# A narrow product dropped from a stream of matmuls, and the feed states laid out with a gap

## Chip, cores and metric

One Trainium2 chip, and one of its cores. The metric is the device time of one execution in microseconds (us). The kernel before takes 2060.71 us (median of three runs).

## What is computed

Two transformer blocks of different kinds, each two layers deep, over 256 tokens of width 1024, all in float32. What the change touches is the feed-forward part of each layer ("feed"), four of them in a run:

```python
def conv_gated_ffn(x, w_up, conv_w, conv_b, w_down):      # block one, both layers
    h = x @ w_up
    h = lax.conv_general_dilated(h, conv_w[:, None, :], ...) + conv_b
    gate, val = jnp.split(h, 2, axis=-1)
    return (jax.nn.silu(gate) * val) @ w_down

    gt, up = jnp.split(h @ w_ffn_in[l], 2, axis=-1)       # block two, both layers
    x = x + (jax.nn.silu(gt) * up) @ w_ffn_out[l]
```

The hidden width is 2816. The hidden state, `silu(gate) * val`, is what this document calls the feed state.

## The kernel before

**Three products for one.** Every float32 factor is split into a high part (rounded to the type fp32r) and a low part (what is left). `passes` (lines 146 to 148) makes three fp32r matmuls for each product: high by high, one with a low part, the other with the other low part. Each is one weight load (the stationary operand, 128x128) and one stream of the moving operand.

**The stream of weights.** All weights of the program go through one `Stream`, cut into 600 halves of 1024 columns (4096 bytes in each partition). For a half, SP loads it (line 334), ACT makes the high part (L345), POOL makes the low part (L354), and TensorE uses both. High and low parts stand in four slots each (`w_hi`, `w_lo`). A `Unit` is a run of halves that makes one result. Units come in three layouts:

- "features": the weights are stationary, the activations `x` move, 256 columns. A half has 24 such matmuls.
- "tokens": the activations are stationary, the weights move, 512 columns. A half has 12.
- a tuple, here called held: the same roles as "tokens", with the result held in `y` over many units. This is the layout of the products by `w_down` and `w_ffn_out`. One unit has two halves, j = 0 and j = 1, and each half takes one of the two blocks of 128 rows (k-blocks) of a feed state.

**A feed.** The hidden width is worked in eleven pieces of 256. For piece i there are two feature units (gate and value, two halves each, 48 matmuls a unit), and one held unit (`add_down`, 24 matmuls), which comes one piece later. So the order on TensorE in the middle of a feed is: held unit of piece i-1, gate unit i+1, value unit i+1, held unit of piece i, and so on. The order is that of the list `units`; nothing else sets it. After a held unit comes a feature unit 9 + 8 times in the two layers of block one, and as often in block two, 34 in all. At the end of a block's second layer three held units stand in a row, and no feature unit of the feed follows them.

**The narrow product.** Lines 400 and 401 put one more matmul into 34 places: where a feature unit follows a held one, and has nothing of its own to wait for, TensorE first multiplies a 128x128 block of `x` by itself into the result bank. The next matmul starts that bank anew, so the value is used nowhere.

```python
if part == 0 and j == 0 and u.ready is None and h and isinstance(self.halves[h - 1][2].layout, tuple):
    pe.matmul(u.out[:, 0:P], u.x[0][:, 0, 0:P], u.x[0][:, 0, 0:P], start=True, stop=True)
```

**The feed states and where things stand.** ACT writes the high part of a feed state (`hid_hi`, L869 in block one, L1486 in block two), DVE the low part (`hid_lo`, L911 and L1491), each for two k-blocks at once. There are three pairs of blocks in turn, `[P, 6, T]`, each block 1024 bytes in a partition, one right behind the other. The start of a tile in its partition, modulo 256, follows from the order in which the program takes its memory (`Area`):

| tile | start modulo 256 | against the weights |
|---|---|---|
| `w_hi`, `w_lo`, every half and every 128-column block of them | 32 | 0 |
| `x_hi`, `x_lo` (what moves in the feature units) | 224 | 64 below |
| `hid_hi`, `hid_lo`, both k-blocks, both blocks of the program | 32 | 0 |
| `merged_hi`, `merged_lo`, `mem_hi`, `mem_lo` (stationary in other units of this form) | 224 | 64 below |

Of the kernel before, what the change touches and what calls it, by code (L numbers as in the profile page):

```python
# [21 lines left out]
F32 = mybir.dt.float32  # L22
F32R = mybir.dt.float32r
I32 = mybir.dt.int32
ALU = mybir.AluOpType
ACT = mybir.ActivationFunctionType
AX_X = mybir.AxisListType.X

P = 128
T = 256  # L30
# [21 lines left out]
SBUF_END = 229344  # L52
# [91 lines left out]
def passes(pe, out, lhs, rhs, start, stop, skip=False):  # L144

    pe.matmul(out, lhs[0], rhs[0], start=start, stop=False, skip_group_check=skip)  # L146
    pe.matmul(out, lhs[0], rhs[1], start=False, stop=False, skip_group_check=skip)  # L147
    return pe.matmul(out, lhs[1], rhs[0], start=False, stop=stop, skip_group_check=skip)  # L148
# [131 lines left out]
        return Area(self.nc, self.at, self.end)  # L280


def banks(nc, name, first, count=1):

    with ExitStack() as stack:
        if first:
            stack.enter_context(nc.psum_tensor(f"{name}_below", [P, first * HALF], F32))
        t = stack.enter_context(nc.psum_tensor(name, [P, count * HALF], F32))
    return t
# [11 lines left out]
class Stream:  # L301
# [82 lines left out]
    def pe(self, pe, pos):  # L384

        sig = self.sig
        for p in range(self.at_pe, min(pos, len(self.parts))):
            h, part = self.parts[p]
            n, i, u, j = self.halves[h]
            if part == 0:  # L390
                if ("pe", h) in self.hooks:
                    self.hooks["pe", h](pe)
                if j == 0:
                    for key in u.need:
                        pe.wait_ge(*sig.at(*key))
                pe.wait_ge(*sig.at("low", h))
            hi, lo = self.hi[:, h % HALVES, :], self.lo[:, h % HALVES, :]
            if u.layout == "features":
                w = [v.rearrange("p (k c) -> p k c", k=KD) for v in (hi, lo)]
                if part == 0 and j == 0 and u.ready is None and h and isinstance(self.halves[h - 1][2].layout, tuple):  # L400
                    pe.matmul(u.out[:, 0:P], u.x[0][:, 0, 0:P], u.x[0][:, 0, 0:P], start=True, stop=True)
                for k in range(4 * part, 4 * part + 4):
                    if u.ready is not None and j == 0:
                        u.ready(pe, k)
                    mm = passes(pe, u.out[:, j * T:(j + 1) * T], [v[:, k, :] for v in w], [v[:, k, :] for v in u.x],
                                k == 0, k == KD - 1)
            elif u.layout == "tokens":
                w = [v.rearrange("p (k c) -> p k c", k=2) for v in (hi, lo)]
                k = 2 * j + part
                for tt in range(TT):  # L410
                    mm = passes(pe, u.out[tt], [v[:, k, tt * P:(tt + 1) * P] for v in u.x], [v[:, part, :] for v in w],
                                k == 0, k == KD - 1)
            else:
                k, last = u.layout
                if u.ready is not None:
                    u.ready(pe, j, part)
                tt = part
                for half in range(2):
                    c = slice(half * HALF, (half + 1) * HALF)
                    mm = passes(pe, u.out[tt][:, c], [v[:, j, tt * P:(tt + 1) * P] for v in u.x], [hi[:, c], lo[:, c]],  # L420
                                k == 0 and j == 0, last and j == 1)
                    if last and j == 1 and not (tt == TT - 1 and half == 1):
                        mm.then_inc(*sig.up("summed", u.more, tt, half))
            if part == 1:
                mm.then_inc(*sig.up("product", h))
        self.at_pe = max(self.at_pe, pos)
# [410 lines left out]
class Feed1:  # L837


    def __init__(self, net, l):  # L840
        self.net, self.l = net, l
        sig, chunk, m = net.sig, net.chunk1, net.mem1
# [6 lines left out]
        def conv_unit(n, i, val):  # L849
# [2 lines left out]
            c0 = 2 * i + (22 if val else 0)  # L852
            view = bank[:, :].rearrange("p (i t) -> p i t", i=2)
            g, hid = m["gates"][:, i % 2, :, :], m["hid"][:, i % 2, :, :]
            hs = [v[:, 2 * (i % 3):2 * (i % 3) + 2, :] for v in net.hs1]

            def late(act, n):
                i, val = n // 2, n % 2
                if not val:
                    if i >= 2:  # L860
                        act.wait_ge(*sig.at("hid", l, i - 2))
                    act.wait_ge(*sig.at("tapped", l, n))
                    act.activation(m["gates"][:, i % 2, :, :], m["conv"][:, n % 3, :, :], ACT.Silu
                                   ).then_inc(*sig.up("silu", l, i))
                else:
                    act.wait_ge(*sig.at("hid", l, i))
                    if i >= 3:
                        act.wait_ge(*sig.at("product", self.down[i - 3].last))
                    act.activation(net.hs1[0][:, 2 * (i % 3):2 * (i % 3) + 2, :], m["hid"][:, i % 2, :, :], ACT.Copy  # L869
                                   ).then_inc(*sig.up("hid_high", l, i))  # L870

            def act(act):
# [12 lines left out]
            def dve(dve):  # L885
# [10 lines left out]
                if val:  # L896
                    dve.wait_ge(*sig.at("silu", l, i))
                    dve.wait_ge(*sig.at("tapped", l, n))
                    if i >= 2:
# [4 lines left out]
            u = Unit([(chunk(l, f"{'val' if val else 'up'}{i}"), 2)], "features", net.xs, bank, need,  # L904
                     ready=ready if n == 0 else None, act=act, dve=dve)
            return u

        def low(i):
            def dve(dve):
                dve.wait_ge(*sig.at("hid_high", l, i))  # L910
                dve.tensor_tensor(net.hs1[1][:, 2 * (i % 3):2 * (i % 3) + 2, :], m["hid"][:, i % 2, :, :],  # L911
                                   net.hs1[0][:, 2 * (i % 3):2 * (i % 3) + 2, :].bitcast(F32), ALU.subtract
                                   ).then_inc(*sig.up("hid_low", l, i))
            return dve

# [19 lines left out]

    def add_down(self, i):
        net, l = self.net, self.l
        u = Unit([(net.chunk1(l, f"down{i}"), 2)], (2 * i, i == 10), [v[:, 2 * (i % 3):2 * (i % 3) + 2, :] for v in net.hs1],
                 [net.y[:, tt * D:(tt + 1) * D] for tt in range(TT)],
                 [("hid_low", l, i)] + (list(net.down_need(l)) if i == 0 else []), more=("down", l))  # L940
        self.down.append(u)
        return u
# [530 lines left out]
class Feed2:  # L1473


    def __init__(self, net, l):
        self.net, self.l = net, l
        sig, chunk, m = net.sig, net.chunk2, net.mem2
# [3 lines left out]
        def high(act, i):  # L1482
            act.wait_ge(*sig.at("hid", "second", l, i))
            if i >= 3:
                act.wait_ge(*sig.at("product", self.down[i - 3].last))
            act.activation(net.hs2[0][:, 2 * (i % 3):2 * (i % 3) + 2, :], m["hid"][:, i % 2, :, :], ACT.Copy  # L1486
                           ).then_inc(*sig.up("hid_high", "second", l, i))

        def low(dve, i):
            dve.wait_ge(*sig.at("hid_high", "second", l, i))  # L1490
            dve.tensor_tensor(net.hs2[1][:, 2 * (i % 3):2 * (i % 3) + 2, :], m["hid"][:, i % 2, :, :],  # L1491
                              net.hs2[0][:, 2 * (i % 3):2 * (i % 3) + 2, :].bitcast(F32), ALU.subtract
                              ).then_inc(*sig.up("hid_low", "second", l, i))

        def gate_unit(i):
# [46 lines left out]

    def add_down(self, i):
        net, l = self.net, self.l
        u = Unit([(net.chunk2(l, f"fout{i}"), 2)], (2 * i, i == 10), [v[:, 2 * (i % 3):2 * (i % 3) + 2, :] for v in net.hs2],
                 [net.y[:, tt * D:(tt + 1) * D] for tt in range(TT)], [("hid_low", "second", l, i)], more=("fout", l))
        self.down.append(u)
        return u
# [1101 lines left out]
class Net:  # L2650
# [47 lines left out]
    def first_memory(self, area):  # L2698
        nc = self.nc
# [9 lines left out]
        mixer, feed = area.rest(), area.rest()  # L2709
# [21 lines left out]
        self.par = mixer.take("par1_sb", [P, DEPTH, NPC1])  # L2731
        self.ys = [v[:, :, :] for v in ys]
        m["conv"], m["gates"], m["hid"] = (feed.take(n, [P, c, 2, T]) for n, c in (("conv", 3), ("gates", 2), ("hid", 2)))
        self.hs1 = [feed.take(f"hid_{n}", [P, 6, T], F32R)[:, :, :] for n in ("hi", "lo")]
        self.rot1 = [banks(nc, "rot0", 2), banks(nc, "rot1", 3)]
        self.spread1 = banks(nc, "spread", 0, 2)
        s0, s1, s2 = banks(nc, "s0", 2), banks(nc, "s1", 0, 2), banks(nc, "s2", 3)
# [6 lines left out]
    def second_memory(self, area):  # L2744
        nc = self.nc
        self.mem2 = m = {}
        self.tables = area.take("tables", [P, 4, T])
        start = area.at + 192

        def place(name, at, shape, dt=F32):  # L2750
            return Area(nc, start + 1024 * at, SBUF_END).take(name, shape, dt)
# [38 lines left out]
        m["mv"], m["mn"] = place("mv2", 78, [P, TT, D])[:, :, :], pair("mem", 16)  # L2790
        m["ms"] = pair("merged", 0)
        m["gates"], m["hid"] = place("gates2", 48, [P, 2, 2, T]), place("hid2", 52, [P, 2, 2, T])
        self.hs2 = [Area(nc, start + 64 + 1024 * (56 + 6 * i), SBUF_END).take(f"hid2_{n}", [P, 6, T], F32R)[:, :, :] for i, n in enumerate(("hi", "lo"))]
        self.xn2 = place("xn2", 32, [P, TT, D])
        m["gain"] = place("final_gain", 16, [P, D])
        rest = Area(nc, start + 1024 * 109, SBUF_END)
# [183 lines left out]
```

## Time and profile before

| what | value |
|---|---|
| three runs | 2062.12, 2058.79, 2060.71 us; median 2060.71 |
| the profiled execution | 2059.68 us |
| its span, first to last instruction | 2057.9 us |
| TensorE's granted clock, mean | 0.997 |
| busy: TensorE (PE) / weight loads (PEld) / POOL / ACT / DVE | 2004.3 / 1863.2 / 1500.7 / 1074.8 / 866.8 us |

The profiled execution is 1.03 us below the median, and 1.78 us of it lie outside the span. The times of single instructions are read from a timeline of TensorE. One row of it is one matmul: its start in us from the span's start, its length, the line, and what it writes and reads. Lengths overlap, since the tail of one matmul runs beside the next. What a matmul costs is therefore the step from its start to the next one's start. A row has hundredths of a us, so a step is worked out from the first and the last row of many.

### The profile page before, as it was taken

The page shows a single profiled execution, that of the slowest core. Times are in us where ns is not written, and L with a number is a line of the kernel's source. Part 1 is how long each engine was busy: PE and PEld are TensorE (multiplying, and loading weights), DVE is VectorE, ACT ScalarE, POOL GpSimd, SP SyncE. Part 2 cuts the span into 40 slices and gives each one's busy share as a digit, 9 for nine tenths or more (in the row PEclk, how much of TensorE's full clock was granted, in tenths as well). Part 3 has the DMA queues.
Part 4 walks back from the last instruction along what each step waited for, and adds up shares of the span by engine and source line. Part 5 has one row for each costly group of instructions (what it writes and reads, how often), then busy time and mean ns, then how long its engine had stood idle before and what let it go on. Part 6 is the DMA issues. An engine that isn't in the chain of part 4 may idle for free.

```text
span 2057.9 us, 38626 instructions
## 1 busy us (share of the span) xinstructions
PE 2004.3 (97%) x16645; PEld 1863.2 (91%) x16645; DVE 866.8 (42%) x1482; ACT 1074.8 (52%) x1537; POOL 1500.7 (73%) x630
## 2 busy tenths in 40 slices
PE   7999998999998999999999999999999999999998
PEld 6888997888988999999999899989999999998998
DVE  5443237356446558465112311255484751132112
ACT  5555555555556654266445544475532664445444
POOL 6679988679976645466778788865454677787886
PEclk9999999999999999999999999999999999999999
DMA  8435553435553423235445455543232444455553
GB/s 343 150 141 205 191 189 140 149 129 198 186 174 124 144 83 128 100 127 181 146 165 201 164 195 195 194 144 125 103 124 97 151 162 155 163 196 168 198 187 133
DMA packets 47193, 331.84 MB, mean 161 GB/s; under 512 B 5168, under 2 KB 5552, under 8 KB 8112
## 3 DMA queue, kind: packets, MB, share of 16 engines
q1 hardware_dynamic: 47024, 329.38, 46.1%
q8 instruction: 131, 2.15, 0.4%
q14 instruction: 38, 0.31, 0.0%
HBM read 328.31 MB, written 1.05 MB: 160 GB/s over the span
## 4 chain that ended last, share of the span: by engine, by line
PE 66%; DVE 2%; ACT 1%; issue 0%; POOL 0%; DVEq 0%; ACTq 0%
PE bank L146 16%; PE bank L148 15%; PE bank L147 15%; PE y L148 3%; PE y L147 3%; PE y L146 3%; PE bank L2012 1%; PE bank L2024 1%; PE bank L2022 1%; PE bank L2071 1%; PE bank L2055 1%; PE bank L1852 1%; PE bank L2067 1%; POOL w_lo L354 0%; PE bank L1953 0%
## 5 line engine op out<-in xcount | busy, mean ns | idle before, releaser
L354 POOL TENSOR_TENSOR w_lo<-w_raw,w_hi 128x1024 fp32r<-128x1024 f32 x600 | 1466.7, 2454 | 542.6 <-ACT w_hi L345 542.0
L345 ACT ACTIVATE w_hi<-w_raw 128x1024 fp32r<-128x1024 f32 x600 | 635.2, 1061 | 845.4 <-PE bank L148 697.5
L146 PE MATMUL bank<-x_hi,w_hi 128*128 128x256 f32 x2944 | 846.2, 287 | 27.8 <-POOL w_lo L354 17.6
L148 PE MATMUL bank<-x_hi,w_lo 128*128 128x256 f32 x2944 | 820.0, 279 | 0.0
L147 PE MATMUL bank<-x_lo,w_hi 128*128 128x256 f32 x2944 | 819.9, 278 | 0.0
L146 PEld LDWEIGHTS bank<-x_hi,w_hi 128*128 128x128 f32 x2944 | 556.8, 189 | 48.8 <-issue 23.8
L147 PEld LDWEIGHTS bank<-x_lo,w_hi 128*128 128x128 f32 x2944 | 557.3, 189 | 5.1 <-issue 4.8
L148 PEld LDWEIGHTS bank<-x_hi,w_lo 128*128 128x128 f32 x2944 | 557.1, 189 | 0.0
L889 DVE SCALAR_TENSOR_TENSOR conv<-bank,par_sb,conv 128x254 f32<-128x254 f32 (+1 forms) x176 | 76.8, 478 | 205.4 <-ACT conv L877 203.8
L1491 DVE TENSOR_TENSOR hid_lo<-hid,hid_hi 128x512 fp32r<-128x512 f32 x22 | 45.0, 2046 | 235.1 <-ACT hid_hi L1486 235.1
L146 PE MATMUL y<-w_hi,hid_hi 128*128 128x512 f32 x352 | 137.6, 391 | 3.9 <-DVE hid_lo L911 2.6
L147 PE MATMUL y<-w_lo,hid_hi 128*128 128x512 f32 x352 | 137.2, 390 | 0.0
L148 PE MATMUL y<-w_hi,hid_lo 128*128 128x512 f32 x352 | 137.1, 389 | 0.0
L146 PEld LDWEIGHTS y<-w_hi,hid_hi 128*128 128x128 f32 x352 | 66.1, 188 | 18.0 <-DVE hid_lo L911 3.4
L1631 DVE SCALAR_TENSOR_TENSOR conv<-bank,par_sb,conv 128x255 f32<-128x255 f32 (+1 forms) x144 | 62.5, 477 | 41.2 <-ACT conv L1622 39.5
L148 PEld LDWEIGHTS y<-w_hi,hid_lo 128*128 128x128 f32 x352 | 66.1, 188 | 13.9
L147 PEld LDWEIGHTS y<-w_lo,hid_hi 128*128 128x128 f32 x352 | 66.1, 188 | 12.4
L1755 DVE SCALAR_TENSOR_TENSOR gate<-gate,bank 128x512 f32<-128x512 f32 x16 | 11.0, 687 | 122.2 <-PE bank L148 122.2
L146 PE MATMUL bank<-w_hi,x_hi 128*128 128x512 f32 x128 | 53.1, 415 | 0.0
L148 PE MATMUL bank<-w_hi,x_lo 128*128 128x512 f32 x128 | 50.3, 393 | 0.0
L147 PE MATMUL bank<-w_lo,x_hi 128*128 128x512 f32 x128 | 50.2, 393 | 0.0
L877 ACT ACTIVATE conv<-bank,par_sb 128x256 f32<-128x256 f32 x88 | 44.1, 551 | 0.0
(424 smaller groups left out, 2990.6 us busy)
## 6 DMA issues: line engine op xcount, KB each, us to landing
w_raw<-w SPq DMA_DIRECT2D x298, 1024.0 KB, 4.8
ln_rows<-ln_rows SPq DMA_DIRECT2D x4, 1024.0 KB, 7.5
w_raw<-w SPq DMA_DIRECT2D x4, 512.0 KB, 3.5
mem_tok<-mem SPq DMA_DIRECT2D x2, 1024.0 KB, 5.0
const_sb<-const SPq DMA_DIRECT2D x1, 1536.0 KB, 8.2
par_sb<-par SPq DMA_DIRECT2D x2, 553.5 KB, 10.9
xn<-xT SPq DMA_DIRECT2D x1, 1024.0 KB, 4.8
x_tok<-x SPq DMA_DIRECT2D x1, 1024.0 KB, 6.8
```

The lines of the kernel that those rows point to most:

```text
L146: pe.matmul(out, lhs[0], rhs[0], start=start, stop=False, skip_group_check=skip)
L147: pe.matmul(out, lhs[0], rhs[1], start=False, stop=False, skip_group_check=skip)
L148: return pe.matmul(out, lhs[1], rhs[0], start=False, stop=stop, skip_group_check=skip)
L345: act.activation(self.hi[:, h % HALVES, :], self.raw[:, n % RAWS, i * HW:(i + 1) * HW], ACT.Copy).then_inc(*sig.up("high", h))
L354: pool.tensor_tensor(self.lo[:, h % HALVES, :], self.raw[:, n % RAWS, i * HW:(i + 1) * HW], self.hi[:, h % HALVES, :].bitcast(F32), ALU.su ...
L877: ins = act.activation(cb[:, j, :], view[:, j, :], ACT.Identity, scale=taps[:, 2, c0 + j:c0 + j + 1], bias=bias[:, c0 + j:c0 + j + 1])
L889: ins = dve.scalar_tensor_tensor(cb[:, j, tap:T], view[:, j, 0:T - tap], taps[:, 2 - tap, c0 + j:c0 + j + 1], cb[:, j, tap:T], ALU.mult, A ...
L1491: dve.tensor_tensor(net.hs2[1][:, 2 * (i % 3):2 * (i % 3) + 2, :], m["hid"][:, i % 2, :, :], net.hs2[0][:, 2 * (i % 3):2 * (i % 3) + 2, :] ...
L1631: ins = dve.scalar_tensor_tensor(cb[:, j, tap:T], two(b)[:, j, 0:T - tap], taps[:, 3 - tap, c0 + j:c0 + j + 1], cb[:, j, tap:T], ALU.mult, ...
L1852: pe.matmul(bank[b][:, :], K("ones"), m["keys"][:, j, :, :].rearrange("p i t -> p (i t)"), start=True, stop=True).then_inc(*sig.up("key_su ...
L2012: mm = pe.matmul(yd[g][r, (n % 4) * CH:(n % 4 + 1) * CH], h["mt"][r, n, :], h["t"][r, n, :], start=True, stop=True)
L2022: pe.matmul(yd[g][r, c], h["ti"][r, n, :], h["y"][r, n, :], start=True, stop=True)
```

## The change

The narrow product goes. The feed states, in both blocks, are laid out anew: each pair of k-blocks has 2560 bytes in place of 2048, and its second block stands 192 bytes (high part) or 240 bytes (low part) farther on than right behind the first. Modulo 256 the second block of the high part then stands at 224, that is 64 below the weights, and that of the low part at 16, that is 16 below. The first blocks stay at 32, as the weights. The low parts' tiles start 1536 bytes later; no other tile moves. What ACT and DVE write as one row of 512 they now write as two rows of 256.

```diff
+STATE_GAPS = (("hi", 48), ("lo", 60))
+
+
+def state_pairs(area, name, gap):
+
+    whole = area.take(name, [P, 3, 2 * T + 128], F32R)
+    return [whole[:, i, 0:2 * (T + gap)].rearrange("p (a t) -> p a t", a=2)[:, :, 0:T] for i in range(3)]
...
             if u.layout == "features":
                 w = [v.rearrange("p (k c) -> p k c", k=KD) for v in (hi, lo)]
-                if part == 0 and j == 0 and u.ready is None and h and isinstance(self.halves[h - 1][2].layout, tuple):
-                    pe.matmul(u.out[:, 0:P], u.x[0][:, 0, 0:P], u.x[0][:, 0, 0:P], start=True, stop=True)
...
-                    act.activation(net.hs1[0][:, 2 * (i % 3):2 * (i % 3) + 2, :], m["hid"][:, i % 2, :, :], ACT.Copy
+                    act.activation(net.hs1[0][i % 3], m["hid"][:, i % 2, :, :], ACT.Copy
...
-        u = Unit([(net.chunk1(l, f"down{i}"), 2)], (2 * i, i == 10), [v[:, 2 * (i % 3):2 * (i % 3) + 2, :] for v in net.hs1],
+        u = Unit([(net.chunk1(l, f"down{i}"), 2)], (2 * i, i == 10), [v[i % 3] for v in net.hs1],
...
-        self.hs1 = [feed.take(f"hid_{n}", [P, 6, T], F32R)[:, :, :] for n in ("hi", "lo")]
+        self.hs1 = [state_pairs(feed, f"hid_{n}", gap) for n, gap in STATE_GAPS]
...
-        self.hs2 = [Area(nc, start + 64 + 1024 * (56 + 6 * i), SBUF_END).take(f"hid2_{n}", [P, 6, T], F32R)[:, :, :] for i, n in enumerate(("hi", "lo"))]
+        states = Area(nc, start + 64 + 1024 * 56, SBUF_END)
+        self.hs2 = [state_pairs(states, f"hid2_{n}", gap) for n, gap in STATE_GAPS]
```

The same replacement stands in `low` of both feeds, and in `high` and `add_down` of the second.

Only TensorE's order changes. This is the end of the first held unit of the program and the start of the gate unit behind it, on TensorE before the change:

```order
L147 MATMUL y<-w_lo,hid_hi 128x512
L148 MATMUL y<-w_hi,hid_lo 128x512
L401 MATMUL bank<-x_hi 128x128
L146 MATMUL bank<-x_hi,w_hi 128x256
L147 MATMUL bank<-x_lo,w_hi 128x256
```

And the same place with the change:

```order
L147 MATMUL y<-w_lo,hid_hi 128x512
L148 MATMUL y<-w_hi,hid_lo 128x512
L146 MATMUL bank<-x_hi,w_hi 128x256
L147 MATMUL bank<-x_lo,w_hi 128x256
L148 MATMUL bank<-x_hi,w_lo 128x256
```

The narrow matmul between the two units is gone, there and in 33 other places; nothing else on any engine changes its place.

## Rows read from the trace of the kernel before

**Rows 1.** The page's head and its first part.

```profile
span 2057.9 us, 38626 instructions
PE 2004.3 (97%) x16645; PEld 1863.2 (91%) x16645; DVE 866.8 (42%) x1482; ACT 1074.8 (52%) x1537; POOL 1500.7 (73%) x630
```

**Rows 2.** Windows: us, busy of each engine (instructions), granted clock, DMA share, GB/s.

```profile
1178.66:1195.13 16.47, 16.47 (x123) 15.52 (x122) 2.69 (x2) 7.38 (x8) 14.47 (x7) 1.00 0.56 193
154.79:160.09 5.30, 5.30 (x48) 5.30 (x46) 4.02 (x5) 2.18 (x4) 5.30 (x3) 1.00 0.47 159
```

**Rows 3.** Line 401, the narrow product: shortest, median, longest in ns.

```profile
L401 PE MATMUL bank<-x_hi x34: 222/222/299, 147.6 to 2013.4; 128*128 128x128 f32 x34
```

**Rows 4.** Timeline of TensorE, held unit to feature units, block two.

```profile
1181.40 0.39 PE L146 MATMUL y<-w_hi,hid_hi 128*128 128x512 f32 x1
...
1184.12 0.22 PE L401 MATMUL bank<-x_hi 128*128 128x128 f32 x1
...
1185.04 0.28 PE L147 MATMUL bank<-x_lo,w_hi 128*128 128x256 f32 x1
...
1186.97 0.28 PE L146 MATMUL bank<-x_hi,w_hi 128*128 128x256 f32 x1
...
1189.69 0.28 PE L146 MATMUL bank<-x_hi,w_hi 128*128 128x256 f32 x1
```

**Rows 5.** Timeline of TensorE, feature matmuls after a wait inside a unit.

```profile
154.36 0.36 PE L146 MATMUL bank<-x_hi,w_hi 128*128 128x256 f32 x1 [1.04 <-POOL w_lo L354]
...
154.79 0.28 PE L146 MATMUL bank<-x_hi,w_hi 128*128 128x256 f32 x1
...
159.97 0.28 PE L148 MATMUL bank<-x_hi,w_lo 128*128 128x256 f32 x1
```

**Rows 6.** Timeline of TensorE, the narrow product behind a wait, two places.

```profile
167.31 0.30 PE L401 MATMUL bank<-x_hi 128*128 128x128 f32 x1 [1.57 <-POOL w_lo L354]
...
167.85 0.28 PE L146 MATMUL bank<-x_hi,w_hi 128*128 128x256 f32 x1
...
170.23 0.28 PE L146 MATMUL bank<-x_hi,w_hi 128*128 128x256 f32 x1
...
471.48 0.30 PE L401 MATMUL bank<-x_hi 128*128 128x128 f32 x1 [1.62 <-POOL w_lo L354]
...
472.02 0.28 PE L146 MATMUL bank<-x_hi,w_hi 128*128 128x256 f32 x1
...
474.49 0.28 PE L146 MATMUL bank<-x_hi,w_hi 128*128 128x256 f32 x1
```

**Rows 7.** Timeline of TensorE, held units on `merged`, stationary 64 below the weights.

```profile
1129.03 0.39 PE L146 MATMUL y<-w_hi,merged_hi 128*128 128x512 f32 x1
...
1148.26 0.39 PE L146 MATMUL y<-w_hi,merged_hi 128*128 128x512 f32 x1
```

**Rows 8.** Timeline of TensorE, token units on `mem`, stationary 64 below the weights.

```profile
1004.29 0.40 PE L147 MATMUL bank<-w_lo,mem_hi 128*128 128x512 f32 x1
...
1006.63 0.40 PE L148 MATMUL bank<-w_hi,mem_lo 128*128 128x512 f32 x1
...
1034.57 0.40 PE L148 MATMUL bank<-w_hi,mem_lo 128*128 128x512 f32 x1
...
1035.50 0.28 PE L146 MATMUL bank<-x_hi,w_hi 128*128 128x256 f32 x1
...
1037.54 0.28 PE L146 MATMUL bank<-x_hi,w_hi 128*128 128x256 f32 x1
...
1748.61 0.40 PE L148 MATMUL bank<-w_hi,mem_lo 128*128 128x512 f32 x1
...
1751.58 0.28 PE L146 MATMUL bank<-x_hi,w_hi 128*128 128x256 f32 x1
```

**Rows 9.** Low parts on DVE, and TensorE's waits for them (us, times, longest).

```profile
L911 DVE TENSOR_TENSOR hid_lo<-hid,hid_hi x22: 679/683/2690, 140.6 to 599.4; 128x512 fp32r<-128x512 f32 x22
...
PE y L146 <- DVE hid_lo L911: 2.6, 3, 1.0
```

More of the change, by code:

```diff
@@ L854, in conv_unit @@
             g, hid = m["gates"][:, i % 2, :, :], m["hid"][:, i % 2, :, :]
-            hs = [v[:, 2 * (i % 3):2 * (i % 3) + 2, :] for v in net.hs1]
+            hs = [v[i % 3] for v in net.hs1]
             def late(act, n):
@@ L910, in dve @@
                 dve.wait_ge(*sig.at("hid_high", l, i))
-                dve.tensor_tensor(net.hs1[1][:, 2 * (i % 3):2 * (i % 3) + 2, :], m["hid"][:, i % 2, :, :],
-                                   net.hs1[0][:, 2 * (i % 3):2 * (i % 3) + 2, :].bitcast(F32), ALU.subtract
+                dve.tensor_tensor(net.hs1[1][i % 3], m["hid"][:, i % 2, :, :],
+                                   net.hs1[0][i % 3].bitcast(F32), ALU.subtract
                                    ).then_inc(*sig.up("hid_low", l, i))
@@ L1485, in high @@
                 act.wait_ge(*sig.at("product", self.down[i - 3].last))
-            act.activation(net.hs2[0][:, 2 * (i % 3):2 * (i % 3) + 2, :], m["hid"][:, i % 2, :, :], ACT.Copy
+            act.activation(net.hs2[0][i % 3], m["hid"][:, i % 2, :, :], ACT.Copy
                            ).then_inc(*sig.up("hid_high", "second", l, i))
@@ L1490, in low @@
             dve.wait_ge(*sig.at("hid_high", "second", l, i))
-            dve.tensor_tensor(net.hs2[1][:, 2 * (i % 3):2 * (i % 3) + 2, :], m["hid"][:, i % 2, :, :],
-                              net.hs2[0][:, 2 * (i % 3):2 * (i % 3) + 2, :].bitcast(F32), ALU.subtract
+            dve.tensor_tensor(net.hs2[1][i % 3], m["hid"][:, i % 2, :, :],
+                              net.hs2[0][i % 3].bitcast(F32), ALU.subtract
                               ).then_inc(*sig.up("hid_low", "second", l, i))
@@ L1544, in add_down @@
         net, l = self.net, self.l
-        u = Unit([(net.chunk2(l, f"fout{i}"), 2)], (2 * i, i == 10), [v[:, 2 * (i % 3):2 * (i % 3) + 2, :] for v in net.hs2],
+        u = Unit([(net.chunk2(l, f"fout{i}"), 2)], (2 * i, i == 10), [v[i % 3] for v in net.hs2],
                  [net.y[:, tt * D:(tt + 1) * D] for tt in range(TT)], [("hid_low", "second", l, i)], more=("fout", l))
```

## The prediction

> **What bounds the kernel.** I read the page first: TensorE is busy 2004.3 of 2057.9 us, and POOL, the next, 1500.7 [rows 1]. Second, a window of one piece of a feed, from a held unit to the next held unit: 16.47 us, of which TensorE works 16.47 and POOL 14.47, at a granted clock of 1.00, the upper of its two levels, 2.4 GHz [rows 2]. So in a feed a step of TensorE is a step of the kernel. Third, the timeline of TensorE, for the step from one matmul's start to the next.
>
> The reader is to see there that one form of matmul has more than one pace. Feature matmuls from 1185.04 to 1189.69 us are 41 steps in 4.65 us, 113.3 ns each [rows 4]; I call this the even pace. From 154.79 to 159.97 us, after a wait, 44 steps of the same form take 5.18 us, 117.7 ns each [rows 5]: the uneven pace, 4.4 ns dearer, and it lasts from one half to the next. The granted clock is 1.00 in that window too [rows 2], so the clock is not the cause. The 512-column matmuls of a held unit on feed states (stationary at the weights' place modulo 256) have 12 steps from 1181.40 to 1184.12 us, 226.7 ns each [rows 4]. Those on `merged`, 64 below the weights, have 84 steps in 19.23 us, 228.9 ns each [rows 7], and those on `mem`, also 64 below, 10 steps in 2.34 us, 234 ns each [rows 8]. The pace thus goes with where the operands stand and with how the stream was entered.
>
> **The change part by part.**
>
> *The narrow product goes, 34 times [rows 3].* From its start at 1184.12 us to the 49th feature matmul behind it at 1189.69 us are 5.57 us; 48 matmuls at the even pace are 5.44 [rows 4]. A narrow product with the unrest behind it costs 0.13 us, all of it on the path: 34 x 0.13 = 4.4 us gained.
>
> *The second half of each held unit reads its stationary operand at new places.* That is 11 units in each of 4 feeds, 44 halves of 12 matmuls. Two of three load the high part, now 64 below the weights as `merged` is: 8 x 2.2 ns = 0.018 us a half. One of three loads the low part, 16 below, for which no row exists; I take the feed states' own 226.7 ns, the nearer of the two places. 44 x 0.018 = 0.8 us lost. The bounds are nothing (226.7 ns kept) and `mem`'s 234 ns for all twelve: 12 x 7.3 = 0.088 us a half, 3.9 us in all. A gain isn't to be had: no such matmul is faster than 226.7 ns in the rows read.
>
> *The joint: the gate unit now follows the held unit at once.* No joint in the trace leads from states at the weights' place into feature matmuls without a narrow product or a wait. The nearest rows are joints from 64 below: the last 512-column matmul on `mem` starts at 1034.57 us, the 25th feature matmul at 1037.54; 1748.61 to 1751.58 us is the same [rows 8]. That is 2.97 us, against 0.2267 + 24 x 0.1133 = 2.947 with nothing lost: 0.023 us, and from 1035.50 us on, the seventh matmul, the 18 steps are 113.3 ns again. I take this, since the high part now stands just there. For the 32 joints without a wait: 0.7 us lost. The bounds are nothing, and a first half that is uneven throughout: 24 x 4.4 ns = 0.106 us, 3.4 us in all. Beyond that it is a rival below.
>
> *Two joints have a wait.* At 167.31 and 471.48 us the narrow product waited some 1.6 us for POOL; after the first the pace was even (21 steps in 2.38 us), after the second uneven (21 steps in 2.47 us) [rows 6]. Without it I take the uneven pace at both, as after the wait at 154.36 us [rows 5]. At the second nothing is lost by that; at the first 96 matmuls x 4.4 ns = 0.4 us.
>
> *What I cost at nothing.* ACT and DVE write two rows of 256 in place of one of 512, as many elements; TensorE waited for `hid_lo` three times, 2.6 us together [rows 9]. DVE's median there is 683 ns, so even half as much again would add 1 us over these three; elsewhere the step of a whole piece, 16.47 us, lies before the next use. No engine gets work that it didn't have, and no queue is passed. With a piece 0.1 us shorter POOL would be next, but it has 16.47 - 14.47 = 2.0 us to spare in it [rows 2].
>
> The sum: -4.4 + 0.8 + 0.7 + 0.4 = -2.5 us, 2057.2 us for the profiled execution (2059.68). That one lies 1.0 us below the median of the runs; against the median it is 2060.7 - 2.5 = **2058.2 us**. From bound to bound this case goes from 2056.3 (only the gain) to -4.4 + 3.9 + 3.4 + 0.4 = +3.3, 2064.0.
>
> **The rivals.**
>
> *The gate unit enters unevenly and stays so (slower).* The place is the joint, the price 4.4 ns for each of the 96 feature matmuls up to the next held unit: 0.42 us. 32 x 0.42 = 13.4; with 0.4 and 0.8 lost and 4.4 gained, +10.2 us, 2070.9. It decides from 25 uneven matmuls a joint: then 0.13 - 0.018 us is used up. For it: an uneven stretch doesn't mend itself, neither in the 44 steps of rows 5 nor in the 21 behind a narrow product [rows 6], and the last stationary block before the joint stands 16 below the weights, a place that no row has. Against it: both joints from 64 below came out even after six matmuls [rows 8]. If the pace mends at the value unit, 48 matmuls on, it is 32 x 0.21 = 6.8 us lost in place of 13.4: +3.6, 2064.3.
>
> *The place makes no difference (faster).* Then the held units keep 226.7 ns, the joint is free, and the narrow product's price is the whole effect: -4.4 us, 2056.3. For it: feature matmuls read weights and `x` 64 apart and do run evenly. Against it: 226.7, 228.9 and 234 ns for one form at one clock [rows 4, 7, 8]. The Trainium skill states this rule, which speaks against giving the feed states a gap at all ("SBUF — State Buffer", section "Who interferes with whom"): TensorE has one read port for the moving operand and another, independent, for the weight load, and only the port pair shared by DVE and GpSimd causes contention. By that rule this rival holds; the trace doesn't agree, since the same form has three paces in it. What else would make them differ no row says.
>
> *The places are shifted, but not what matters.* If the pace in the second half settles as `mem`'s did, 3.9 us go and the joint is as forecast: 2061.2, no change that can be seen. It lies inside the bounds of the first case and has its chance there.
>
> **How the numbers follow.** The forecast with its bounds gets 0.58: two joints of the nearest kind agree, and the unknown low part is one block in three. That the place makes no difference, or the joint and the second half are free, 0.16. Mended at the value unit 0.10. Uneven to the end 0.14. Anything else 0.02. A difference under 0.2%, 4.1 us, is about what a measurement of this kernel can't tell from none. Faster by more needs less than 2056.6: the second rival and a tenth of the forecast, 0.22. Slower by more needs over 2064.8: uneven to the end, half of the mended case and the rest, 0.20. Between them 0.58. The range leaves out the uneven case and half of the mended one; it ends at 2064.3, and begins 1.4 us (the highest run above the median) under the second rival, at 2054.9.
>
> **What would show it.** Right: no row of the narrow product; the 12 steps of a held unit's second half at 226.7 to 229 ns; from the last held matmul to the 25th feature matmul 2.95 to 2.98 us; a piece in the middle of a feed 16.47 - 0.13 + 0.04 = 16.38 us. Wrong: feature steps of 117.7 ns after the joints and a piece of some 16.8 us; a second half near 234 ns; or a piece of 16.34 us with 226.7 ns throughout, which would say that the place costs nothing.

## The result, and the profile after

| | median, us | runs (lowest to highest) |
|---|---|---|
| before, same chip | 2060.15 | 4 (2058.79 to 2062.12) |
| with the change | 2073.44 | 4 (2071.84 to 2074.79) |

The ratio is 1.0063, with a 95% interval from 1.0046 to 1.0081: slower, by 13.3 us between the medians. The forecast was 2058.2; what came is the first rival, whose price was 2070.9. The profiled execution is the run of 2071.84 us, 12.2 us over that of before.

The page of the changed kernel, its head and first part (the lines that answer to [rows 1]):

```profile
span 2070.1 us, 38558 instructions
...
PE 2016.5 (97%) x16611; PEld 1872.2 (90%) x16611; DVE 866.8 (42%) x1482; ACT 1074.7 (52%) x1537; POOL 1498.9 (72%) x630
```

TensorE has 34 matmuls fewer and is busy 12.2 us longer; that is the whole growth of the span. No other engine's busy time moved by more than 1.8 us, and that one (POOL) went down.

Windows of TensorE in the middle of a feed of block two: a whole piece, from the start of one gate unit to the next, and the second half of one held unit (columns as in [rows 2]):

```profile
1189.86:1206.69 16.83, 16.83 (x121) 15.81 (x120) 2.69 (x2) 7.36 (x8) 14.39 (x7) 1.00 0.54 189
1187.10:1189.86 2.76, 2.76 (x14) 2.25 (x12) 0.00 (x0) 1.06 (x1) 2.45 (x2) 1.00 0.32 53
```

The piece takes 16.83 us against 16.47 of before [rows 2], at the same granted clock of 1.00, and TensorE still works all of it. The text ahead named some 16.8 us as the mark of the rival and 16.38 as its own.

The timeline of TensorE over that piece shows where it goes:

```profile
1184.38 0.39 PE L146 MATMUL y<-w_hi,hid_hi 128*128 128x512 f32 x1
...
1187.10 0.39 PE L146 MATMUL y<-w_hi,hid_hi 128*128 128x512 f32 x1
...
1189.63 0.39 PE L148 MATMUL y<-w_hi,hid_lo 128*128 128x512 f32 x1
1189.86 0.28 PE L146 MATMUL bank<-x_hi,w_hi 128*128 128x256 f32 x1
...
1195.51 0.28 PE L146 MATMUL bank<-x_hi,w_hi 128*128 128x256 f32 x1
...
1201.17 0.39 PE L146 MATMUL y<-w_hi,hid_hi 128*128 128x512 f32 x1
...
1203.93 0.39 PE L146 MATMUL y<-w_hi,hid_hi 128*128 128x512 f32 x1
...
1206.69 0.28 PE L146 MATMUL bank<-x_hi,w_hi 128*128 128x256 f32 x1
```

Read it by steps. The held unit's first half, on the unmoved blocks, is 12 steps in 2.72 us, the old 226.7 ns. Its second half, on the moved ones, is 2.76 us. Then the gate unit enters: 48 steps from 1189.86 to 1195.51 are 5.65 us, 117.7 ns each, and the 48 of the value unit to 1201.17 are 5.66 us, the same. That is the uneven pace of [rows 5], for all four halves. The next held unit's first half, though its blocks did not move, takes 2.76 us (1201.17 to 1203.93); in the kernel before it takes 2.74 (1178.66 to 1181.40 [rows 2, 4]). All 32 joints without a wait are entered like this, in both blocks, to within 1 ns a step. At two of them a wait of 1.1 or 1.2 us for POOL breaks the uneven stretch after 48 matmuls; at two others, the last of each block, 192 feature matmuls follow and all of them run at the uneven pace.

The waits of TensorE with the change (us in all, times, longest):

```profile
PE bank L146 <- POOL w_lo L363: 20.8, 7, 11.3
...
PE y L146 <- DVE hid_lo L918: 2.7, 4, 1.1
```

And before:

```profile
PE bank L146 <- POOL w_lo L354: 17.6, 5, 11.3
...
PE bank L401 <- POOL w_lo L354: 3.2, 2, 1.6
```

The waits for POOL are those of before: there 17.6 us fell on L146 and 3.2 on the narrow product, 20.8 together. The wait for `hid_lo` is 2.7 us against 2.6 [rows 9]. So the loss is not in the waits: none that the forecast took to be hidden came into the open.

### The profile page after: what moved, and what is told of

It reads as the page before. It is cut to its first block, busy times and chain, and to the rows that moved or that the text cites. A ratio compares the mean times of both kernels' runs of the same rounds, so it can differ in the third digit from the quotient of the medians.

```text
span 2070.1 us, 38558 instructions
## 1 busy us (share of the span) xinstructions
PE 2016.5 (97%) x16611; PEld 1872.2 (90%) x16611; DVE 866.8 (42%) x1482; ACT 1074.7 (52%) x1537; POOL 1498.9 (72%) x630
## 4 chain that ended last, share of the span: by engine, by line
PE 66%; DVE 2%; ACT 1%; issue 0%; POOL 0%; DVEq 0%; ACTq 0%
PE bank L146 16%; PE bank L147 15%; PE bank L148 15%; PE y L146 3%; PE y L147 3%; PE y L148 3%; PE bank L2019 1%; PE bank L2031 1%; PE bank L2029 1%; PE bank L2078 1%; PE bank L2062 1%; PE bank L1859 1%; PE bank L2074 1%; POOL w_lo L363 0%; PE bank L1960 0%
## 5 line engine op out<-in xcount | busy, mean ns | idle before, releaser
L146 PE MATMUL bank<-x_hi,w_hi 128*128 128x256 f32 x2944 | 849.6, 289 | 31.1 <-POOL w_lo L363 20.8
L146 PEld LDWEIGHTS bank<-x_hi,w_hi 128*128 128x128 f32 x2944 | 560.8, 190 | 53.4 <-issue 28.3
L146 PE MATMUL y<-w_hi,hid_hi 128*128 128x512 f32 x352 | 139.0, 395 | 4.0 <-DVE hid_lo L918 2.7
L146 PEld LDWEIGHTS y<-w_hi,hid_hi 128*128 128x128 f32 x352 | 66.1, 188 | 19.5 <-DVE hid_lo L918 4.0
L146 PE MATMUL bank<-w_hi,x_hi 128*128 128x512 f32 x128 | 52.7, 412 | 0.0
```

## The experiments

The change has two parts. Two theories were open: that the narrow product itself makes the gate unit enter evenly ("narrow"), and that it was the feed states' new place that spoils the entry ("place"). The first two runs undo one part each.

### Only the narrow product removed

The kernel before, its layout as it was, without the two lines:

```diff
-                if part == 0 and j == 0 and u.ready is None and h and isinstance(...):
-                    pe.matmul(u.out[:, 0:P], u.x[0][:, 0, 0:P], u.x[0][:, 0, 0:P], start=True, stop=True)
```

> No narrow product, the feed states as they were (both k-blocks at the weights' place modulo 256). Two theories of why all 34 joints of the changed kernel are uneven (117.8 ns a feature matmul). Theory 'place': the new places of the second k-block (its half runs at 230.7 ns and not 226.7) spoil the joint; with the states at the old place the held unit's 226.7 ns lead evenly into 113.3 ns, and the time is 2060.2 - 4.4 = 2055.8 us. Theory 'narrow': the narrow product alone sets the even pace, wherever the states stand; then the joints are uneven here too, 32 x (0.42 - 0.13) + 0.4 = 9.7 us over the kernel before, 2069.9 us, and the second half stays at 226.7 ns.

Measured: 2069.87 us (4 runs) against 2059.22 of before (13 runs), ratio 1.0055 [1.0040, 1.0070]. The timeline of TensorE at one joint:

```profile
1205.07 0.39 PE L146 MATMUL y<-w_hi,hid_hi 128*128 128x512 f32 x1
...
1207.79 0.28 PE L146 MATMUL bank<-x_hi,w_hi 128*128 128x256 f32 x1
...
1219.10 0.39 PE L146 MATMUL y<-w_hi,hid_hi 128*128 128x512 f32 x1
...
1221.82 0.39 PE L146 MATMUL y<-w_hi,hid_hi 128*128 128x512 f32 x1
```

The window of that piece, from gate unit to gate unit:

```profile
1207.79:1224.54 16.75, 16.75 (x121) 15.81 (x120) 2.67 (x2) 7.37 (x8) 14.39 (x7) 1.00 0.54 187
```

The held unit's second half is 2.72 us, as it was. The 96 feature matmuls behind it take 11.31 us, 117.8 ns each. So the old place does not lead into an even gate unit either: what made it even was the narrow product, and taking it away costs 10.6 us by the medians with no layout touched. Most of the change's loss, 10.6 of 13.3 us, stands in its first edit. The next held unit's first half (1219.10 to 1221.82) is 2.72 us here, though the stream ahead of it is just as uneven as in the changed kernel, where it was 2.76: the uneven stream alone does not lengthen it.

### Only the gap, the narrow product kept

The changed kernel, with the two lines back:

```diff
+                if part == 0 and j == 0 and u.ready is None and h and isinstance(...):
+                    pe.matmul(u.out[:, 0:P], u.x[0][:, 0, 0:P], u.x[0][:, 0, 0:P], start=True, stop=True)
```

> The new places of the feed states, with the narrow product kept. Both theories: the second half of a held unit costs 12 x 4 ns = 0.048 us more, 44 of them 2.1 us. Theory 'narrow': the joint is even as before, 2060.2 + 2.1 = 2062.3 us. Theory 'place': the narrow product enters from a stream out of step and may mend it or not; if it doesn't, 2060.2 + 2.1 + 32 x 0.42 = 2075.7 us.

Measured: 2061.79 us (10 runs) against 2059.22, ratio 1.0011 [1.0001, 1.0020]. TensorE's timeline at one joint:

```profile
1231.48 0.39 PE L146 MATMUL y<-w_hi,hid_hi 128*128 128x512 f32 x1
...
1234.25 0.22 PE L410 MATMUL bank<-x_hi 128*128 128x128 f32 x1
...
1239.82 0.28 PE L146 MATMUL bank<-x_hi,w_hi 128*128 128x256 f32 x1
```

```profile
1234.25:1250.76 16.51, 16.51 (x122) 15.52 (x121) 2.68 (x2) 7.38 (x8) 14.46 (x7) 1.00 0.56 192
```

From the narrow product to the 49th feature matmul are 5.57 us, just as before [rows 4]: the joint is even again. What the gap costs by itself is the second half, 2.764 us in place of 2.720: 44 halves x 0.044 = 1.9 us. By the medians the two edits add up, 10.6 + 2.6 against 13.3 us. By the piece they nearly do: 0.28 us (16.75 for 16.47) and 0.04 (16.51) make 0.32, and with both edits it is 0.36 (16.83). The missing 0.04 us is the next held unit's first half, which is 2.76 us only with both edits at once; why is open.

### Both parts 64 below

The joint had been sized by `mem`, whose high and low parts both stand 64 below the weights. Here the feed states stand just there, with no narrow product.

```diff
-STATE_GAPS = (("hi", 48), ("lo", 60))
+STATE_GAPS = (("hi", 48), ("lo", 48))
```

> No narrow product; both parts' second k-block 64 below the weights, which is where the trace of before has joints that came out even after six matmuls (from `mem`). Theory 'place': the low part's 16 is what spoils it; here the second half runs at 228.9 ns and the joint is even: -4.4 + 44 x 0.027 + 32 x 0.023 + 0.4 = -2.1, 2058.1 us. Theory 'narrow': uneven as in the changed kernel, 2072 to 2074 us.

Measured: 2070.26 us (4 runs) against 2059.22, ratio 1.0058 [1.0042, 1.0075].

```profile
1219.09 0.39 PE L146 MATMUL y<-w_hi,hid_hi 128*128 128x512 f32 x1
...
1221.84 0.28 PE L146 MATMUL bank<-x_hi,w_hi 128*128 128x256 f32 x1
...
1227.49 0.28 PE L146 MATMUL bank<-x_hi,w_hi 128*128 128x256 f32 x1
```

This timeline of TensorE has the second half at 2.75 us, which is 229 ns a step, as `merged` [rows 7], and not the 234 of `mem`; and the 48 steps behind it are 5.65 us, uneven. So the place that led evenly into the gate unit in [rows 8] leads unevenly here, and the place of the last block alone does not decide. What else counts this run does not show: the units on `mem` also read all their blocks from that place, write to another tile, and have a pace of their own, 234 ns.

### Many places in one kernel

Each of the three pairs of feed states got a gap of its own, in each block, so one kernel tries six places. There is no narrow product in these.

```diff
-STATE_GAPS = (("hi", 48), ("lo", 60))
...
+STATE_GAPS = ((('hi', (0, 48, 0)), ('lo', (48, 0, 60))), (('hi', (16, 32, 60)), ('lo', (16, 32, 60))))
...
-    return [whole[:, i, 0:2 * (T + gap)].rearrange(...)[:, :, 0:T] for i in range(3)]
+    return [whole[:, i, 0:2 * (T + gaps[i])].rearrange(...)[:, :, 0:T] for i in range(3)]
```

A gap counts elements of 4 bytes. So 16 puts the second block 64 bytes above the weights, and 48, which is 192 bytes, is written as 64 below, since places are given modulo 256.

> No narrow product; each of the three pairs of feed states in each block has places of its own, so that one run shows six joints. Second k-block, bytes modulo 256 against the weights, high/low part: block one pairs 0/-64, -64/0, 0/-16; block two pairs +64/+64, +128/+128, -16/-16. Theory 'place': some pairs give 113.3 ns behind the joint and some 117.8, the same at every piece of one pair; the time is 2060.2 - 4.4 + 0.42 x (number of uneven joints). Theory 'narrow': all 34 are uneven, some 2070 us or above.

Measured: 2069.05 us (one run). Windows of two pieces in a row in block two, from gate unit to gate unit; the first is entered from a pair 64 above, the second from a pair 128 above:

```profile
1239.58:1256.43 16.85, 16.85 (x122) 15.82 (x120) 2.69 (x2) 7.37 (x8) 14.40 (x7) 1.00 0.56 187
1256.43:1272.77 16.34, 16.34 (x121) 15.40 (x120) 2.68 (x2) 7.39 (x8) 14.38 (x7) 1.00 0.57 194
```

One of the six places gives an even joint, without any filler. That raised the question whether there is a cheap one.

### Smaller fillers

The kernel before, with the narrow product cut to other sizes, one after the other by joint (columns loaded, columns streamed). The value is used nowhere, as before.

```diff
+FILLERS = ((64, 64), (32, 32), (64, 128), (128, 64), (32, 128), (128, 32), (32, 64))
...
-                    pe.matmul(u.out[:, 0:P], u.x[0][:, 0, 0:P], u.x[0][:, 0, 0:P], start=True, stop=True)
+                    m, n = FILLERS[self.joints % len(FILLERS)]
+                    self.joints += 1
+                    pe.matmul(u.out[0:m, 0:n], u.x[0][:, 0, 0:m], u.x[0][:, 0, 0:n], start=True, stop=True)
```

> The kernel before, but with narrow products of other sizes: the 34 joints take in turn 64x64, 32x32, 64x128, 128x64, 32x128, 128x32 and 32x64 (columns loaded x columns streamed) in place of 128x128. Theory 'step' (formed from the runs before: a joint was even where the last held matmul's step was 231 ns or longer, by a delay of its stream against the next load, and uneven at 229 or shorter): any small product shifts the next load against the stream, and the shift decides; some sizes give 113.3 ns, others 117.8, the same at each of a size's joints. A loading of 64 or 32 columns costs less than the narrow product's 0.13 us, some 0.05 to 0.1 us. Theory 'narrow': it takes a load of 128 columns, as long as that of the product behind it; 128x64 and 128x32 are even, the others uneven, near 0.42 us a joint. Time: 2059.2 us less up to 1 us if all are even, up to 2059.2 + 34 x 5/7 x 0.3 = 2066.5 us if five of seven are uneven.

Measured: 2063.96 us (one run). Two joints in the timeline of TensorE, a filler that streams 32 columns and one that streams 64, and the windows of the pieces that they open:

```profile
235.71 0.18 PE L406 MATMUL bank<-x_hi 128*128 128x32 f32 x1
235.74 0.36 PE L146 MATMUL bank<-x_hi,w_hi 128*128 128x256 f32 x1
...
252.17 0.19 PE L406 MATMUL bank<-x_hi 128*32 128x64 f32 x1
252.20 0.36 PE L146 MATMUL bank<-x_hi,w_hi 128*128 128x256 f32 x1
```

```profile
235.71:252.17 16.46, 16.46 (x122) 15.44 (x121) 4.78 (x10) 9.24 (x12) 15.24 (x7) 1.00 0.55 193
252.17:269.08 16.91, 16.91 (x123) 15.90 (x122) 4.78 (x10) 9.22 (x12) 15.23 (x7) 1.00 0.54 189
```

Every filler of 32 or of 128 streamed columns leaves the gate unit even, and each costs 0.132 us with the first half behind it, the quarter-sized one as much as the full one. Every filler of 64 streamed columns leaves it uneven. How many columns are loaded makes no difference. (Both statements are on joints without a wait; at the two joints with one, (32, 32) and (128, 64) were followed by the uneven pace.) A smaller filler therefore buys nothing; the price does not go with the filler's own work. (In a row 128*32 is what is loaded, partitions by columns, and 128x64 what is streamed.)

### Three more scans

The numbers alone change, here from those of the first scan (-) to those of the next three (+), one kernel each:

```diff
-STATE_GAPS = ((('hi', (0, 48, 0)), ('lo', (48, 0, 60))), (('hi', (16, 32, 60)), ('lo', (16, 32, 60))))
+STATE_GAPS = ((('hi', (32, 0, 32)), ('lo', (0, 32, 48))), (('hi', (8, 24, 56)), ('lo', (8, 24, 56))))
+STATE_GAPS = ((('hi', (0, 16, 48)), ('lo', (16, 0, 16))), (('hi', (4, 40, 16)), ('lo', (4, 40, 48))))
+STATE_GAPS = ((('hi', (0, 0, 8)), ('lo', (8, 24, 0))), (('hi', (0, 8, 0)), ('lo', (40, 16, 16))))
```

> No narrow product; second k-block against the weights, high/low part in bytes: block one pairs +128/0, 0/+128, +128/-64; block two pairs +32/+32, +96/+96, -32/-32. Theory 'step': the joints behind a last step of 231 ns or more are even (113.3 ns), those of 229 or less uneven (117.8); with +128 in both parts the last step was 233 ns, so at least one of the three pairs with +128 in one part is even, and a cheaper second half than 2.796 us (all at the weights' place: 2.720) may come with it. Theory 'place' in its plain form (what counts is where the last stationary block stands): the pair 0/+128 is even, +128/0 and +128/-64 are not. Time 2059.2 - 4.4 + 0.42 x (number of uneven joints) + second halves: 2062 to 2071 us.

Measured: 2066.96 us (one run). Windows of two pieces of block two, entered from a pair 32 above and from one 96 above:

```profile
1236.24:1252.67 16.43, 16.43 (x121) 15.40 (x120) 2.68 (x2) 7.39 (x8) 14.46 (x7) 1.00 0.56 192
1252.67:1269.54 16.87, 16.87 (x121) 15.81 (x120) 2.69 (x2) 7.37 (x8) 14.37 (x7) 1.00 0.55 187
```

The guess that a long last step before the joint makes it even fell here: an even joint stood behind a last step of 229 ns and uneven ones behind 231 and 235.

> No narrow product; second k-block against the weights, high/low part in bytes: block one pairs 0/+64, +64/0, -64/+64; block two pairs +16/+16, -96/-96, +64/-64. Theory 'step': as in the run before, even behind a last step of 231 ns or more only. Rival 'narrow': the even joints of +128/+128 are an exception and all of these are uneven. +16 and -96 are tried for whether a shift inside 32 bytes acts at all; if only whole steps of 32 or 64 bytes count, +16/+16 runs like 0/0: second half 2.720 us, uneven. Time 2062 to 2071 us.

Measured: 2067.57 us (one run). Windows of two pieces of block one, entered from high 0 and low 64 above, and from high 64 above and low 0:

```profile
253.11:269.53 16.42, 16.42 (x121) 15.40 (x120) 4.79 (x10) 9.23 (x12) 15.24 (x7) 1.00 0.53 192
269.53:286.39 16.86, 16.86 (x121) 15.82 (x120) 4.78 (x10) 9.22 (x12) 15.21 (x7) 1.00 0.53 188
```

The first is the cheapest even joint of all: 0.048 us in the held unit's second half and 0.017 in the gate unit's first, 0.065 together against 0.132 for the narrow product.

> No narrow product; second k-block against the weights, high/low part in bytes: block one pairs 0/+32, 0/+96, +32/0; block two pairs 0/-96, +32/+64, 0/+64. If the place decides, the pair 0/+64 is even in block two as it was in block one, with 0.048 us in the second half; the others look for a cheaper even joint. Rival 'history': 0/+64 is uneven here.

Measured: 2062.86 us (one run). In block two all three pairs of this kernel lead evenly; the piece entered from high 0 and low 96 below reads:

```profile
1237.51:1253.92 16.41, 16.41 (x121) 15.39 (x120) 2.68 (x2) 7.40 (x8) 14.43 (x7) 1.00 0.56 192
```

All places in one table: the second block of the pair against the weights, modulo 256, high / low; what the held unit's second half takes over 2.720 us; and, where the joint is even, that with what the gate unit's first half adds. Each is read from TensorE's timeline at three or more joints of its kernel, all alike to 1 ns; a place's joint was the same each time it came.

| uneven joint | over, ns | even joint | over, ns | with the gate unit |
|---|---|---|---|---|
| 0/0, 0/-16, -16/-16, +16/+16 | 0 | 0/+64 | 48 | 65 |
| -64/0, -64/-64 | 27 | +32/0 | 60 | 70 |
| -64/-16 (the change) | 43 | +32/+64 | 65 | 77 |
| 0/-64, 0/+128 | 53 | -96/-96 | 78 | 82 |
| 0/+32, -64/+64 | 70 | +32/+32 | 74 | 83 |
| -32/-32 | 72 | 0/+96, 0/-96 | 59, 76 | 85 |
| +64/0, +64/+64 | 76, 78 | +128/-64, +128/+128, +64/-64 | 83, 76, 60 | 86 |
| +128/0, +96/+96 | 87, 88 | | | |

10 of 26 places lead evenly. I found no rule in the distances that sorts them; that stays open. The table gives places as distances modulo 256; whether the period is 256, and whether the distance from the weights counts or the place by itself, no run tests.

### The cheapest place, everywhere

The changed kernel, with the high parts unmoved and the low parts' second block 64 above the weights:

```diff
-STATE_GAPS = (("hi", 48), ("lo", 60))
+STATE_GAPS = (("hi", 0), ("lo", 16))
```

> No narrow product; only the low part's second k-block is shifted, 64 bytes above the weights (high part as before), in both blocks: the cheapest even joint of the scans. There it lost 0.048 us in the second half and 0.017 us in the first half of the gate unit, against 0.13 us for the narrow product. Theory 'place decides, the same at every joint of a pair': all joints without a wait are even and the time is 2059.2 - 34 x 0.067 + 10 x 0.048 = 2057.4 us, faster than both kernels, if by a tenth of a per cent. Rival 'history': the scans' joints were even because the neighbouring pairs had other places; with one place throughout the stream enters each held unit in another phase and the joints are uneven, 2070 us.

Measured: 2057.47 us (11 runs) against 2061.02 of before, run again beside it (15 runs), ratio 0.9989 [0.9980, 0.9998]. Page, window and timeline of TensorE:

```profile
span 2054.8 us, 38558 instructions
...
PE 2002.5 (97%) x16611; PEld 1859.1 (90%) x16611; DVE 870.2 (42%) x1482; ACT 1075.0 (52%) x1537; POOL 1501.1 (73%) x630
```

```profile
1198.72:1215.12 16.40, 16.40 (x122) 15.41 (x121) 2.68 (x2) 7.38 (x8) 14.48 (x7) 1.00 0.56 192
```

```profile
1195.95 0.39 PE L146 MATMUL y<-w_hi,hid_hi 128*128 128x512 f32 x1
...
1198.72 0.28 PE L146 MATMUL bank<-x_hi,w_hi 128*128 128x256 f32 x1
...
1209.61 0.39 PE L146 MATMUL y<-w_hi,hid_hi 128*128 128x512 f32 x1
```

The second half is 2.77 us, and the 96 feature matmuls take 10.89 us, 113.4 ns each. All 32 joints without a wait are entered so. They gain 32 x (0.132 - 0.065) = 2.1 us, and the second halves of the other 12 held units lose 12 x 0.048 = 0.6: some 1.6 us. The ratio says 0.0011 x 2061 = 2.3, anything from 0.4 to 4.1 by its interval, which ends just under 1. So it is a small gain, 0.1%, but this version beats both kernels. The two profiled executions alone would not show it: of the 3.1 us between their spans only 0.9 lie in the feeds, whose first pieces are entered behind other waits and came out 0.3 us shorter to 0.7 us longer. That the even joints of this place came only from the mixture of pairs ("history") is ruled out; for the other nine it is not tested.

This run and the one with only the narrow product removed have the same number of instructions on TensorE, in the same order, and differ, modulo 256, in where one block in four of the feed states stands: a piece of 16.40 us against 16.75, at a granted clock of 1.00 in both. They also differ in the stride of the pairs, the start of the low parts' tiles and the two-row writes. All scans share these, and with 0/-16 or -16/-16 a joint runs as without any gap, second half 2.720 us and uneven at 117.8 ns; so these alone are not the cause.

## Why the prediction was wrong

The step that failed is **the joint**, as the prediction put it: "I take this, since the high part now stands just there", 0.023 us a joint, even after six matmuls. It measured 0.43 us: four halves of 24 matmuls at 4.4 to 4.5 ns too many, 0.107 us each, and no such stretch ended without a wait before the next held unit.

| term of the sum | forecast, us | what the runs showed, us |
|---|---|---|
| narrow product gone | -4.4 | 34 x -0.13 = -4.4 against an even joint |
| second half of the held units | +0.8 | 44 x 0.043 = +1.9 |
| 32 joints without a wait | +0.7 | 32 x 0.43 = +13.7 |
| next held unit's first half | none | 32 x (0.044 - 0.015) = +0.9 |
| two joints with a wait | +0.4 | both uneven, at most +0.4 |
| sum | -2.5 | +12.5 |

The four feeds of the changed kernel take 12.9 us longer in the trace, the rest of the program 0.7 less, and the profiled executions differ by 12.2. The sum thus comes within half a microsecond, in part because what it leaves out cancels: the two joints with 192 matmuls behind them cost 0.9 us more than the third row has, the two broken by a wait 0.6 less, and the feeds' first pieces, entered behind other waits, took from 0.3 us less to 0.7 more a feed.

**The joint.** Two rows of another product [rows 8] stood for it, chosen by place. They agreed with each other, but they were one kind of joint twice. The trace before has four more of that kind, behind units whose stationary operand is `x`, also 64 below (feature matmuls from 27.88, 330.25, 896.88 and 1610.93 us); all four are even after six matmuls, so more such rows would have misled just as well. It also has an uneven entry without any wait, which the prediction did not look at, behind another 512-column product (line 1852):

```profile
658.97 0.59 PE L1852 MATMUL bank<-keys,const_sb 128*128 128x512 f32 x1
...
659.51 0.28 PE L147 MATMUL bank<-x_lo,w_hi 128*128 128x256 f32 x1
...
664.93 0.28 PE L148 MATMUL bank<-x_hi,w_lo 128*128 128x256 f32 x1
```

That is 46 steps in 5.42 us, 117.8 ns each, at a granted clock of 1.00: a wait is not needed for the uneven pace. The prediction's own text had shown that the same place gives `merged` 228.9 ns and `mem` 234, so a stream's state is more than its place; it then priced the joint by the place alone. With the states exactly where `mem` stands, the second half ran at 229 ns and all joints were uneven. The row that bore most on the question was the narrow product itself. In 34 of 34 joints of the trace before, no feature unit of a feed followed a held unit directly; what 0.13 us bought could not be read from a trace that never shows the joint without it. The prediction set that price down as a cost and its removal as a gain; its worth, 96 matmuls x 4.4 ns = 0.42 us a joint, three times the price, came in as a rival only.

**The rival.** Its mechanism was right, and its size of +10.2 too low by the second half (1.9 for 0.8) and by the next held unit, which it had left at its old pace. The point from which it decides, 25 uneven matmuls a joint, was exceeded almost four times. It was given a chance of 0.14. For it the prediction had the observation that no uneven stretch in the trace mended itself, which held in every run; against it, two rows of another place.

**The second half.** The term had the right sign and was inside its bounds (0 to 3.9 us). The low part, taken as free since it stands only 16 below, is indeed free by itself (0/-16: 0 ns), and the high part 64 below costs 27 ns a half, where 8 x 2.2 = 18 were taken. But the two together cost 43: the prices of the two parts do not add.

**The narrow product's price and what hides beneath.** 0.13 us is right (0.132). The two rows of 256 that ACT and DVE write cost nothing that reached TensorE. POOL had room. The two waits went as taken.

**"The place makes no difference".** This rival would have been -4.4 us. The last two runs compared above refute it: of what differs between them only the place of a stationary block is left as a cause, and 0.35 us a piece goes with it. The Trainium skill's rule ("SBUF — State Buffer", section "Who interferes with whom"), by which TensorE's port for the moving operand and that for the weight load are independent and contend with nothing, does not foresee that. Read as "the place cannot matter" it does not agree with these traces, 16.40 against 16.75 us; whether the ports have a part in the difference no run shows.

## What to carry to other kernels

An instruction whose result is unused may be the cause of what stands around it: before it is booked as a cost, price the stream behind it at each pace that the trace shows for that form, and start with the run that takes it away alone. Where TensorE is the bound and a loop joins two forms of matmul, compare the step behind the joint with the best step of that form anywhere in the trace; 4% of the stream behind it (4.4 of 113.3 ns a matmul) was set here by one joint, and an operand moved by 64 bytes repaired it for half of a filler's price. A pace read at one joint is evidence for that joint; another joint from a place that looks the same may come out otherwise.

## What was not expected of the hardware

- One form of matmul, fp32r, 128x128 loaded and 256 columns streamed, with a weight load for each, runs at 113.3 or 117.7 ns a step at a granted clock of 1.00, by how it is entered, and kept its pace for up to 192 matmuls, as long as no wait came between.
- The place of the stationary operand, given modulo 256 against that of the moving one, changes the held unit's half by 0 to 88 ns in 2720. Shifts by 16 bytes, up or down, did nothing by themselves, but with the high part 64 below they did (43 ns with the low part 16 below, 27 without); 32 in either direction did.
- At joints without a wait a filler of 32 or of 128 streamed columns sets the following stream right, one of 64 does not, and the load's width (32, 64 or 128 columns) plays no part.
- Neither the last step's length nor the sum of the delays sorts even from uneven joints: 229 ns and 78 ns over were both in the trace of one place that is even (-96/-96) and of one that is uneven (+64/+64). Which property of a place decides is open, and so are what the narrow product resets and whether the kernel has an even joint that costs less than 0.065 us.
